# Attention to recurrence: the order of VectorE's work, and two of eight weight remainders on GpSimd

### What does this kernel compute?

```python
z = jnp.einsum('btd,dc->btc', x, w_in)
q, k, v, g_attn, hq, hf, hi, g_hg = jnp.split(z, _split_points(), axis=-1)
...
s = jnp.where(valid[None, :, None, None], s, NEG_INF)
m = jnp.maximum(jnp.max(s, axis=-1, keepdims=True), sink)
pexp = jnp.exp(s - m)
denom = jnp.sum(pexp, axis=-1, keepdims=True) + jnp.exp(sink - m)
return jnp.einsum('bnhgqk,bnkhd->bnqhgd', pexp / denom, v.astype(jnp.float32))
...
o_hg, s_fin = _hgrn2(hq, hf, hi, lb, s0)
```

### What was edited?

VectorE's masks and maxima of the last tile, its gating and its unfolding are written ahead of the first remainders. The remainders of chunks 0 and 3 move from VectorE to GpSimd, where they stand between the roots of the last two tiles, with a semaphore of their own. TensorE takes the products of the first projection in another order: ahead of the values matmuls there are the low products of chunk 0 and the high products of chunk 2 (q, f, g), and the sum of squares of the last tile comes after the low products of chunk 3.

```diff
--- before.py
+++ after.py
@@ -147,7 +147,7 @@
     **counted(len(LEVELS) * (NT - 1) + len(DEC_LEVELS), "level_sub level_exp level_prod level_mm level_took"),
     **counted(DEC_BATCH, "rows_done sd_mm sd_done sd_read"), **counted(1, "late_done low_read"), "zeroed": 3,
     **counted(96, "sd_in0 sd_in1"), **counted(32, "sd_in2 sd_in3"), "sd_st0": 80, "sd_st1": 64, "mix_st2": 16 * NT,
-    "x_in0": 16 * (NT - 1), "x_in1": 16, "w_high": KC, "w_split": KC}
+    "x_in0": 16 * (NT - 1), "x_in1": 16, "w_high": KC, "w_split": KC - 2, "block_low": 2}
 OUTPUT_COUNTS = {
     **counted(NT, "m_high m_split mix_ps summed stats_done var_done ve_done rstd_done scaled h_done"),
     **counted(16 * NT, "m_in row_in h_in rows_in p_in"), "ln_in": 32, "low_read": 1,
@@ -201,9 +201,6 @@
         high = high.bitcast(F32)
         eng.wait_ge(*S["w_high"].at(c + 1))
         eng.tensor_tensor(low, whole, high, ALU.subtract).then_inc(S["w_split"].sem, 1)
-
-    def ready(self, pe, S, c):
-        pe.wait_ge(*S["w_split"].at(c + 1))
 
 
 def from_memory(tile, layer):
@@ -274,6 +271,25 @@
                                      in_tokens(self.xh[n][:, :, :].bitcast(F32)), ALU.subtract)
         part.then_inc(S["x_split"].sem, 1)
 
+    def remainder(self, dve, c):
+
+        whole, low, high = self.weights.of(c)
+        dve.wait_ge(*self.S["w_high"].at(c + 1))
+        dve.tensor_tensor(low, whole, high.bitcast(F32), ALU.subtract).then_inc(self.S["w_split"].sem, 1)
+
+    def remainder_beside(self, pool, c):
+
+        whole, low, high = self.weights.of(c)
+        pool.wait_ge(*self.S["w_high"].at(c + 1))
+        pool.tensor_tensor(low, whole, high.bitcast(F32), ALU.subtract).then_inc(self.S["block_low"].sem, 1)
+
+    def ready(self, pe, c):
+
+        if c in (0, 3):
+            pe.wait_ge(*self.S["block_low"].at(1 + c // 3))
+        else:
+            pe.wait_ge(*self.S["w_split"].at({1: 1, 2: 2, 4: 3, 5: 4, 6: 5, 7: 6}[c]))
+
     def project_high(self, pe, whats, c):
 
         S, w = self.S, self.weights
@@ -287,7 +303,7 @@
 
     def project_low(self, pe, whats, c):
         S, w = self.S, self.weights
-        w.ready(pe, S, c)
+        self.ready(pe, c)
         for what in whats:
             mm = pe.matmul(self.banks[what], self.xh[0][:, c, :], w.low[:, c, self.columns[what]], start=False, stop=(c == KC - 1))
             if c == KC - 1:
@@ -743,6 +759,8 @@
             lead.split_low(pool, 0)
             rope_sum(j + 1, 0)
             root(j, 1)
+            for c in (0, 3):
+                lead.remainder_beside(pool, c)
             root(PAIRS, 0)
 
         @block.scalar
@@ -1108,21 +1126,19 @@
             step(PAIRS - 1, 1)
 
             sum_squares(PAIRS - 1, 1)
-            following.remainder(dve, lead.S, 0)
             row_max(PAIRS, 0)
             scale_gate(PAIRS - 1, 1)
             divide(PAIRS, 0)
-            following.remainder(dve, lead.S, 1)
             gated(PAIRS - 1, 1)
             unfold(PAIRS, 0)
-            for c in (2, 3, 4):
-                following.remainder(dve, lead.S, c)
+            for c in (1, 2, 4):
+                lead.remainder(dve, c)
             sum_squares(PAIRS, 0)
-            following.remainder(dve, lead.S, 5)
+            lead.remainder(dve, 5)
             scale_gate(PAIRS, 0)
-            following.remainder(dve, lead.S, 6)
+            lead.remainder(dve, 6)
             gated(PAIRS, 0)
-            following.remainder(dve, lead.S, 7)
+            lead.remainder(dve, 7)
             lead.split_low(dve, 1)
 
         @block.tensor
@@ -1322,18 +1338,19 @@
                 lead.project_high(pe, "qfg", c)
             transpose_gate(PAIRS - 1, 1)
             transpose_probs(PAIRS, 0)
-            for c in (0, 1):
-                lead.project_low(pe, "qfg", c)
+            lead.project_low(pe, "qfg", 0)
+            lead.project_high(pe, "qfg", 2)
             values(PAIRS, 0)
-            for c in (0, 1):
-                lead.project_high(pe, "v", c)
-                lead.project_low(pe, "v", c)
-            for c in (2, 3):
-                lead.project_high(pe, "qfgv", c)
+            lead.project_high(pe, "v", 0)
+            lead.project_low(pe, "v", 0)
+            lead.project_high(pe, "v", 1)
+            lead.project_low(pe, "qfgv", 1)
+            lead.project_high(pe, "v", 2)
+            lead.project_high(pe, "qfgv", 3)
             lead.project_low(pe, "qfgv", 2)
             lead.project_high(pe, "qfgv", 4)
+            lead.project_low(pe, "qfgv", 3)
             sum_squares(PAIRS, 0)
-            lead.project_low(pe, "qfgv", 3)
             lead.project_high(pe, "qfgv", 5)
             lead.project_low(pe, "qfgv", 4)
             lead.project_high(pe, "qfgv", 6)
```

### What did one profiled run look like?

How to read it: one execution, slowest core, us unless ns; L and a number is a source line. 1 busy time by engine, 2 the same in 40 slices (tenths; PEclk the granted TensorE clock), 3 DMA queues, 4 the chain that set the end, 5 groups by cost and what they waited for, 6 DMA issues and landing times. The chain is left out here.

```text
span 2578.2 us, 55189 instructions
## 1 busy us (share of the span) xinstructions
PE 2505.7 (97%) x20706; PEld 2052.6 (80%) x20706; DVE 1706.6 (66%) x3230; ACT 1115.1 (43%) x2542; POOL 1168.0 (45%) x1119
## 2 busy tenths in 40 slices
PE   7999989999999999999999999899999999998998
PEld 6788867888888788878878888688888887887887
DVE  5677776777766677644556777777767776866343
ACT  4455455555555510133324544555555554102331
POOL 1234314655555611487412343155555556115863
PEclk9999999999999999999999999999999999999999
DMA  5445552011110488855634555510111104977432
GB/s 178 147 161 195 182 185 73 26 42 42 42 38 25 173 286 292 273 183 192 250 111 162 173 181 175 199 37 26 51 42 43 38 33 182 316 270 251 161 136 96
DMA packets 176099, 365.44 MB, mean 142 GB/s; under 512 B 19104, under 2 KB 98464, under 8 KB 170272
## 3 DMA queue, kind: packets, MB, share of 16 engines
q1 hardware_dynamic: 175504, 363.11, 41.3%
q10 hardware_dynamic: 432, 0.08, 0.0%
HBM read 227.14 MB, written 137.89 MB: 142 GB/s over the span
## 5 line engine op out<-in xcount | busy, mean ns | idle before, releaser
L124 PE MATMUL r_Z<-w_rec_high,w_rec_xh 128*128 128x512 f32 x960 | 391.1, 407 | 1.8 <-DVE r_kT L1731 0.9
L124 PE MATMUL r_Z<-w_rec_high,w_rec_xl 128*128 128x512 f32 x960 | 376.0, 392 | 0.0
L124 PE MATMUL r_Z<-w_rec_low,w_rec_xh 128*128 128x512 f32 x960 | 375.0, 391 | 0.0
L124 PE MATMUL a_Z<-w_attn_high,w_attn_xh 128*128 128x512 f32 (+1 forms) x816 | 304.6, 373 | 13.8 <-DVE w_attn_low L203 13.8
L124 PE MATMUL a_Z<-w_attn_low,w_attn_xh 128*128 128x512 f32 (+1 forms) x816 | 292.6, 359 | 0.0
L124 PE MATMUL a_Z<-w_attn_high,w_attn_xl 128*128 128x512 f32 (+1 forms) x816 | 292.0, 358 | 0.0
L1503 POOL TENSOR_TENSOR r_qE<-r_qT,r_E 128x256 f32<-128x256 f32 x230 | 183.8, 799 | 197.3 <-ACT r_E L1612 136.8
L1612 ACT ACTIVATE r_E<-r_E 128x512 f32<-128x512 f32 x230 | 145.4, 632 | 292.9 <-DVE r_E L1768 290.4
L124 PEld LDWEIGHTS r_Z<-w_rec_high,w_rec_xh 128*128 128x128 f32 x960 | 180.4, 188 | 39.3 <-issue 3.5
L124 PEld LDWEIGHTS r_Z<-w_rec_high,w_rec_xl 128*128 128x128 f32 x960 | 180.1, 188 | 39.3
L124 PEld LDWEIGHTS r_Z<-w_rec_low,w_rec_xh 128*128 128x128 f32 x960 | 180.7, 188 | 33.3
(11 more groups left out here) (334 smaller groups left out, 6451.0 us busy)
## 6 DMA issues: line engine op xcount, KB each, us to landing
dram_h_rows<-o_hb SPq DMA_DIRECT2D x34, 512.0 KB, 4.2
dram_hT<-o_hT SPq DMA_DIRECT2D x136, 128.0 KB, 2.6
o_raw<-dram_hT SPq DMA_DIRECT2D x34, 512.0 KB, 4.3
o_hb<-dram_h_rows SPq DMA_DIRECT2D x34, 512.0 KB, 3.8
dram_y_all<-o_hb SPq DMA_DIRECT2D x34, 512.0 KB, 4.0
w_attn_xraw<-dram_xT SPq DMA_DIRECT2D x33, 512.0 KB, 5.7
w_rec_whole<-dram_w_in SPq DMA_DIRECT2D x16, 1024.0 KB, 8.8
o_mraw<-dram_mixT SPq DMA_DIRECT2D x32, 512.0 KB, 5.8
```

Source lines behind the costliest of these rows:

```text
L124: mm = pe.matmul(out, a[:, c, :], b[:, c, :], start=(first and c == chunks[0] and a is xh and b is wh), stop=(last and c == chunks[-1] and ...
```

### What were the times without the change?

| what | value |
|---|---|
| median of 3 runs | 2580.55 us (2579.78 to 2582.32) |
| profiled execution | 2580.01 us, its span 2578.2 us |
| PE busy | 2505.7 us (97%) |
| DVE busy | 1706.6 us (66%) |
| ACT busy | 1115.1 us (43%) |
| POOL busy | 1168.0 us (45%) |
| granted TensorE clock, mean | 0.993 |

### Faster or slower?

Change in run time: +0.14%.

The changed kernel takes 2587.18 us against 2582.62 us for the kernel before (medians of 20 runs each): ratio 1.0014, 95% interval 1.0008 to 1.002. It is slower by 4.6 us, a little less than 0.2%.

A forecast was written before the change was run, and what follows sets the result against it. TensorE's wait for VectorE's remainder 1, held by GpSimd, was taken to bound each changeover: 2.3 us lost plus 0.7 at the end, about 3 a layer, 6 in all. Predicted 2585 us, range 2573.5 to 2589.

The forecast's parts named there:

- worked-out loss of 6 us: Both changeovers: 2.3 us lost by the third low part plus 0.7 at the end, about 3 a layer, 6 in all.
- the masks start 3.0 us earlier: Last tile's masks on VectorE: no longer behind remainder 0 (355.70 us, scores done at 352.64), they start 3.0 us earlier.
- GpSimd's piece lasts 4.75 us and holds the small maxima, so that the exponentials come 1.2 us later: Last tile: remainder 0 on GpSimd, 353.5 to 358.3 us, stops VectorE's small maxima; exponentials 1.2 us later than before.
- the two cases: GpSimd holds VectorE's small operations (held likelier, 6 us lost), or does not (3.6 us a layer gained); faster 0.24.
- VectorE's remainder of chunk 1 ends 22.4 us after the first score matmul, and TensorE waits 3.6 us for it: GpSimd's second piece lasts to 370.5 us, VectorE's remainder 1 to 372.8; TensorE waits 3.6 us.
- 0.7 us lost at the end of the stage: End of the changeover: VectorE's last remainder has less TensorE work to hide behind, about 0.7 us.
- 3 us a layer: Each changeover: third low part's products end at 379.7 instead of 377.4 us, 2.3 lost, plus the end's 0.7.
- the case in which GpSimd holds nothing: Rival at both changeovers: VectorE's small operations run freely, 3.6 us a layer gained, 2573.5 us; faster given 0.24.

### Why the forecast of a slight loss held

The forecast was a slower kernel, 2585 us, from a worked-out loss of 6 us, 3 in each layer. The chip lost 4.6 us; the ratio is 1.0014 with an interval of 1.0008 to 1.002.

**The cause.** GpSimd's two remainders, 4.57 us each, shut out VectorE's operations that read two inputs from SBUF. The first holds the small maximum on which the last tile's exponentials wait, for 4.13 us instead of 0.16 (3.39 in the second layer). The second holds VectorE's remainder of chunk 1, for 6.35 and 6.37 us instead of 2.28, and TensorE waits 1.25 and 1.71 us for that. With neither hold (chunk 3 back on VectorE, the maxima read from PSUM) the same order takes 2572.63 us, 14.6 us less than the changed kernel. With the maxima in PSUM alone it takes 2583.80, with chunk 3 back on VectorE alone 2580.51. Call the stage the time from the last tile's first score matmul to the first copy of the recurrence. Over the stages of both layers, in one execution of each kernel, the order without the holds gains 7.4 us on the kernel before, and the two holds together cost 12.1. The held chunk is the larger: taking it away shortens the two stages by 7.6 us with the maximum still held and by 9.1 without, and about 3 of the 9.1 are, by an estimate from the clock of that stretch (0.71 over 10 us), a slow clock in one layer. Taking the held maximum away gives 3.0 with the chunk still held and 4.5 without. TensorE's waits for low parts were all on VectorE's remainders, none on GpSimd's.

**Forecast: the masks start 3.0 us earlier.** In the first layer they did: 2.34 us after the first score matmul instead of 5.32. In the second they came 2.3 us earlier, for there the score matmuls took 2.83 us instead of 1.53. It gained nothing, for the next link was held.

**Forecast: GpSimd's piece lasts 4.75 us and holds the small maxima, so that the exponentials come 1.2 us later.** Measured: 4.57 us, and 1.0 us later. The evidence that the forecast used was one row in which GpSimd waited for VectorE: a root of one element a partition took 2.46 us beside a remainder of 2.28. That the hold goes the other way too was an inference from it; the 4.13 us show it. The trace of the kernel before showed it too, at its start, in rows that the forecast did not use:

```profile
24.84 2.39 POOL L678 TENSOR_TENSOR w_attn_xl<-w_attn_xraw,w_attn_xh 128x1024 fp32r<-128x1024 f32 x1 [16.58 <-ACT w_attn_xh L754]
...
24.96 2.29 DVE L2727 TENSOR_TENSOR lb<-c_e,inverse 128x4 f32<-128x4 f32 x1
```

A VectorE operation on four numbers a partition, both inputs in SBUF, took 2.29 us and ended at 27.25, just after GpSimd's (27.23). In the changed kernel it began 0.30 us ahead of GpSimd's and took 0.16 us. With these rows the choice between the two cases would have been surer. The Trainium skill (SBUF — State Buffer, "Who interferes with whom") says that a VectorE instruction with two SBUF inputs contends with a GpSimd instruction that reads SBUF; this case's traces agree, 4.13 us with both inputs in SBUF and 0.15 with one in PSUM beside the same instruction.

**Forecast: VectorE's remainder of chunk 1 ends 22.4 us after the first score matmul, and TensorE waits 3.6 us for it.** The end was nearly right, 21.9 us; the wait was 1.25 and 1.71 us. What was mis-sized is TensorE's arrival: it had been reckoned at full clock. In the stretch ahead of that wait the granted clock was 0.73 of full speed in the first layer and 0.72 in the second:

```profile
362.00:374.60 12.60, 9.79 (x42) 6.33 (x42) 12.17 (x17) 10.47 (x21) 4.57 (x1) 0.73 0.59 202
...
1640.00:1652.30 12.30, 9.80 (x42) 6.49 (x42) 11.91 (x16) 10.13 (x19) 4.58 (x1) 0.72 0.62 211
```

(Stretch; its length; busy us of PE, PEld, DVE, ACT and POOL; granted clock; DMA share; GB/s.) These are means: from 364 to 370 us the clock was 0.50, the lower of its two levels, behind a wait of TensorE of 2.01 us for the scaled gate. The products came there at 0.43 us each instead of 0.23, so TensorE was slower to reach its wait. The stage was hardly longer for it, because TensorE would have waited for the remainder anyway; this is read from the rows and no run tested it alone. In the kernel before, too, a slow clock at the start of the stage shows in one layer only, and the stages are 36.77 and 36.76 us:

```profile
350.38:360.00 9.62, 7.50 (x46) 5.52 (x47) 6.38 (x14) 6.15 (x16) 0.55 (x1) 0.65 1.01 423
...
1629.32:1639.00 9.68, 5.11 (x47) 3.64 (x48) 6.46 (x14) 6.24 (x16) 0.55 (x1) 1.00 1.02 427
```

**Forecast: 0.7 us lost at the end of the stage.** Measured 0.44: the last remainder has less TensorE work to hide behind. This wait stays with all remainders on VectorE (0.44 to 0.68) and was never the main cost.

**Forecast: 3 us a layer.** Measured 2.4 and 2.3 in the stages. The remainder of chunk 1, which ended 0.5 us earlier than forecast, and the 0.3 us less at the end account for the rest.

**The number.** That the difference came so near is in part luck. 2585 us is 4.4 above the 2580.55 known then, a median of 3 runs; it was set between the worked-out loss of 6 us and the case in which GpSimd holds nothing (2573.5). Over 20 runs the kernel before takes 2582.62 and the changed one 2587.18. The case without a hold, with both chunks on GpSimd, was never run. The nearest kernel, with chunk 3 back on VectorE and the maxima in PSUM, gained 3.7 us in each stage, where 3.6 were reckoned for that case, and 9.7 between the medians, where 7 were.

### What carries over to other kernels?

Work moved to an idle engine is free only if it doesn't shut out the engine it was taken from: before giving GpSimd a long SBUF operation, list the VectorE operations that will run beside it and how many of their inputs lie in SBUF. Here a 0.16 us operation at the head of a chain took on nearly the whole length of the other, 4.13 us. Where it read one input from PSUM the hold went away (0.15 us), and with chunk 0 alone on GpSimd as well a loss of 4.6 us became a gain of 9.7. A row in which a tiny operation takes as long as its neighbour on the other engine is the sign to look for in the trace before, wherever in the program it stands; here there was one, 2.29 us on four numbers a partition, 325 us ahead of the changeover.

### What did the runs show of the hardware that was not expected?

A tensor_scalar with one SBUF tensor and one number a partition, 128x512, is held as well: 0.49 us alone, 2.54 us beside GpSimd's remainder with the maxima in PSUM and chunk 0 alone on GpSimd, ending at 359.32, 0.28 us after that remainder (359.04). So the count of SBUF inputs alone does not tell which operation is held. In the same run the mask copy and the reduction, which read scores in PSUM, ran beside GpSimd at 0.69 and 0.70 us, near their usual 0.69.

Who gets through is decided by tenths of a microsecond: with chunk 0 alone on GpSimd the first small maximum took 3.94 us in one layer and 0.16 in the other, where it was 0.2 us ahead. And one wait of 2.89 us of TensorE was followed by 10 us at a granted clock of 0.71 in one layer and by a granted clock of 1.00 in the other, behind a wait of 2.87.
